# Index keys in split products, paired narrow products and masks as a gate row in a hybrid encoder layer

## The chip, the cores and the metric

The kernel runs on 8 cores of one Trainium2 chip. All cores run one program on their own inputs and exchange nothing. Time is the device time in microseconds of the slowest core, from the first to the last instruction and what the launch adds around it; lower is better.

## The reference

One streaming step of one encoder layer. The part that the change touches, cut to what matters:

```python
xn = rmsnorm(x, attn_pre_norm);  h = xn @ w_in      # columns: g_q g_k g_v g_low(16) g_r a_q a_k a_v i_q(4x64) i_k(64) i_w(4) gates
log_a = log_sigmoid(g_low @ w_gla_gate_up + b_gla_gate) / 16          # GLA decay, 4 heads x 128
# gated linear attention: per-token recurrence S_t = diag(a_t) S_{t-1} + k_t^T v_t, o_t = q_t S_t
# sparse attention: keys chosen per query by an index score
dots = einsum('bqhd,bld->bqhl', q_idx, kidx_all)
index_score = einsum('bqh,bqhl->bql', w_idx * IDX_SCALE, relu(dots))
_, sel = top_k(where(admissible, index_score, -inf), topk)
# then softmax attention over the selected keys, merge of both branches, and a convolutional FFN
```

Shapes: a prompt of 512 frames of 1024 features, a sample stream of 64 frames with 128 cached ones, all in float32. Returned are both outputs, the new keys, values and index keys, the final recurrence state and the last convolution frames.

## The kernel before

Cores 0 to 6 take 126 frames each of the prompt (128 columns with two frames of halo), core 7 the sample. A core recomputes what it needs of the keys of all 512 frames (`xg[:, k, N:]`, feature-major, 8 panels of 128 features) and of its own 128 frames (`xg[:, k, 0:N]`, normalized in `xn`). All weights stream through a ring of 1 MB panels (`slot`, four slots in the first half of the kernel), each holding 16 units of 128x128. SyncE issues every panel's load once the panel before it in the slot has been used.

There are two kinds of products. Plain float32 ones (`project`, `whole`, and the products written out by hand) issue two MATMUL instructions each. Split ones (`keys_of`, `split`) write weights and frames as hi + lo in the fp32r format: ScalarE rounds a row of 8 units to `row_hi` (`hi(name, first, end)`) or a panel of frames to `xg_hi`, VectorE subtracts it from the original (`lo`, `xg_lo`), and TensorE takes three products, hi x hi, hi x lo, lo x hi, one MATMUL instruction each.

All order is written out by hand, one block for each engine, and semaphores link them. `FILLS` numbers every use of the eight PSUM banks; `open_bank` waits until a bank's earlier contents have been read, `close_bank` tells that it is full. TensorE's order at the front, with the lines of the profile:

- warm-up products on a tile of ones (L1106), the sum of squares of the own frames by a ones matrix (`ssq_own`, L1114)
- `low_own`: the first `il` weights (64 index-key columns, 16 low-rank gate columns) on the own frames (L1119); `iq`: the index queries (L1034)
- `il`: index keys and low-rank gate of all 512 frames, plain, 16 instructions (L1126); it needs frames multiplied by the norm gain (`gained`, L658)
- `ssq`: the sum of squares of the 512 frames (L1132), from which ScalarE makes the inverse roots `rs`; `iw`: the index head weights, 8 products of 4 columns (L1137)
- `keys_of("gk", 0)`: GLA keys of head 0 (L1048, L1050, L1054); the index dots of 4 heads, 64 partitions deep (L1146); `gk` 1 to 3
- `z0` to `z3`: low-rank gate times `w_gate_up`, 16 partitions deep, for the prefix (L1154), and `z_own` for the own frames (L1157)
- `ak`, `av` (split), then `aq`, `gq` (L1034) and `gr` (L1087), plain; transposes of values and keys (L1170, L1176); then logits (L1182), and sums over frames (L1188 to L1190), and the rest of the layer.

ScalarE squares the four arriving pieces of the frames (L432), then makes the eight `xg_hi` (L428), `row_hi` (L411), `rs`, and the copies out of PSUM. VectorE multiplies the gain in, adds the squares, makes `xg_lo`, and evacuates the GLA keys with both inverse roots multiplied in (`keys_of_head`). It runs 16 rounds of top-8 on the index score, applies the masks (`prefix`, `own_mask`) to the gates, and takes the scans.

## Time and profile before

| | |
|---|---|
| time, median of 2 runs | 349.55 us (348.86 to 350.23) |
| the profiled execution: its time | 350.52 us |
| its span, slowest core (core 5) | 348.7 us |
| spans of cores 0 to 7 | 346.4, 343.6, 346.9, 342.9, 340.7, 348.7, 344.6, 343.4 us |
| busy on core 5 | PE 329.0, DVE 238.8, ACT 173.4, POOL 15.8 us |
| moved by DMA, core 5 | 81.97 MB |

The profile is of one execution. PE is TensorE's matmul row, PEld its weight loads, DVE VectorE, ACT ScalarE, POOL GpSimd, SP SyncE. A span is from the first to the last instruction of a core.

### The profile page before, as it was taken

How to read it: one execution, taken by the hardware profiler on the slowest of the kernel's cores; microseconds unless marked ns; L12 is line 12 of the kernel's file. 1: busy time of each engine (PE TensorE's matmuls, PEld its weight loads, DVE VectorE, ACT ScalarE, POOL GpSimd, SP SyncE). 2: the span in 40 equal slices, each digit the busy share in tenths (PEclk: the TensorE clock that was granted, in tenths of full speed). 3: DMA queues.
4: the chain of work that ended last, by engine and by line, in shares of the span. 5: the costliest groups of instructions: out<-in, count | busy, mean ns of one | idle time of the engine just before them, and what ended most of it. 6: DMA issues, size and time to landing. Idle time of an engine off the chain costs nothing.

```text
span 348.7 us, 4839 instructions; the slowest of 8 cores (340.7 to 348.7 us)
## 1 busy us (share of the span) xinstructions
PE 329.0 (94%) x1866; PEld 270.5 (78%) x1866; DVE 238.8 (69%) x415; ACT 173.4 (50%) x288; POOL 15.8 (5%) x44
## 2 busy tenths in 40 slices
PE   5799999999999999999989997999999999999992
PEld 5738687799556688569966785789999999997881
DVE  2199999999819966676072966745645565589983
ACT  3189403705439462674474763463333423568942
POOL 1030000001000000000010000000001000030000
PEclk9698998799999999999999996999999999999998
DMA  6999803058993009997385498759999999889801
GB/s 191 300 350 342 295 2 122 5 178 280 300 325 121 0 11 295 320 337 239 125 230 194 161 308 261 269 206 279 365 330 327 345 349 321 298 305 322 334 2 60
DMA packets 14167, 81.97 MB, mean 235 GB/s; under 512 B 1616, under 2 KB 2912, under 8 KB 5312
## 3 DMA queue, kind: packets, MB, share of 16 engines
q1 hardware_dynamic: 12512, 75.20, 64.5%
q0 software_dynamic: 1488, 6.45, 5.1%
q8 instruction: 15, 0.25, 0.3%
q14 instruction: 8, 0.07, 0.1%
q10 hardware_dynamic: 144, 0.01, 0.0%
HBM read 79.86 MB, written 1.79 MB: 234 GB/s over the span
## 4 chain that ended last, share of the span: by engine, by line
PE 76%; DMA 10%; ACT 7%; DVE 5%; issue 1%; SPq 1%; DVEq 0%; ACTq 0%
PE ps L1034 27%; PE ps L1074 6%; PE ps L1069 6%; PE ps L1070 5%; DMA slot<-weights 5%; DMA xg<-x_keys_t 5%; PE ps L1048 4%; PE ps L1087 4%; PE ps L1050 4%; ACT row_hi L411 3%; PE ps L1054 3%; PE ps L1250 3%; PE ps L1256 2%; PE ps L1272 2%; DVE slot_lo L652 2%; PE ps L1188 1%
## 5 line engine op out<-in xcount | busy, mean ns | idle before, releaser
L652 DVE TENSOR_TENSOR slot_lo<-slot,row_hi 128x1024 fp32r<-128x1024 f32 x72 | 84.5, 1219 | 22.6 <-ACT row_hi L411 22.5
L411 ACT ACTIVATE row_hi<-slot 128x1024 fp32r<-128x1024 f32 x72 | 71.7, 1055 | 23.6 <-DMA slot<-weights 22.1
L1034 PE MATMUL ps<-x1t,slot 128*128 128x128 f32 x704 | 79.0, 275 | 0.0
L1034 PEld LDWEIGHTS ps<-x1t,slot 128*128 128x128 f32 x704 | 78.8, 192 | 0.1
L621 ACT ACTIVATE hc<-hbuf,small_sb 128x128 f32<-128x128 f32 x44 | 18.1, 483 | 22.9 <-DVE hbuf L966 22.9
L1048 PE MATMUL ps<-xg_hi,row_hi 128*128 128x512 f32 x48 | 21.7, 453 | 0.0
L976 DVE SCALAR_TENSOR_TENSOR hc<-hbuf,small_sb,hc 128x128 f32<-128x128 f32 x44 | 12.5, 346 | 12.8 <-ACT hc L621 12.8
L1050 PE MATMUL ps<-xg_lo,row_hi 128*128 128x512 f32 x48 | 21.0, 437 | 0.0
L1034 PEld LDWEIGHTS ps<-xn,slot 128*128 128x128 f32 x160 | 18.3, 194 | 0.1
L1034 PE MATMUL ps<-xn,slot 128*128 128x128 f32 x160 | 18.3, 276 | 0.0
L1069 PE MATMUL ps<-row_hi,u_hi 128*128 128x512 f32 x44 | 17.2, 392 | 0.0
L1070 PE MATMUL ps<-row_hi,u_lo 128*128 128x512 f32 x44 | 17.1, 389 | 0.0
L652 DVE TENSOR_TENSOR hbuf<-ps,root_row 128x512 f32<-128x512 f32 x11 | 7.6, 691 | 11.4 <-PE ps L1034 11.4
L606 ACT ACTIVATE hc<-hc 128x256 f32<-128x256 f32 x11 | 4.6, 417 | 20.8 <-DVE hc L981 20.8
L1074 PE MATMUL ps<-slot_lo,u_hi 128*128 128x512 f32 x44 | 13.7, 392 | 0.6 <-DVE slot_lo L652 0.6
L1087 PE MATMUL ps<-slot,xn 128*128 128x512 f32 x32 | 13.9, 592 | 0.0
L1069 PE MATMUL ps<-row_hi,xn_hi 128*128 128x512 f32 x32 | 13.0, 407 | 0.8 <-ACT row_hi L411 0.7
L1048 PEld LDWEIGHTS ps<-xg_hi,row_hi 128*128 128x128 f32 x48 | 10.6, 221 | 3.4 <-issue 1.0
L981 DVE SCALAR_TENSOR_TENSOR hc<-hbuf,small_sb,hc 128x128 f32<-128x128 f32 x44 | 12.5, 347 | 0.4
L1070 PE MATMUL ps<-row_hi,xn_lo 128*128 128x512 f32 x32 | 12.5, 391 | 0.0
L1050 PEld LDWEIGHTS ps<-xg_lo,row_hi 128*128 128x128 f32 x48 | 10.6, 220 | 2.3
L1054 PE MATMUL ps<-xg_hi,slot_lo 128*128 128x512 f32 x48 | 11.9, 389 | 0.0
(243 smaller groups left out, 575.8 us busy)
## 6 DMA issues: line engine op xcount, KB each, us to landing
slot<-weights SPq DMA_DIRECT2D x68, 1024.0 KB, 7.3
xg<-x_keys_t SPq DMA_DIRECT2D x4, 512.0 KB, 15.0
x_rows_sb<-x_rows POOLq DMA_DIRECT2D x1, 1536.0 KB, 19.1
gains_sb<-gains POOLq DMA_DIRECT2D x2, 512.0 KB, 9.7
cache_sb<-cache POOLq DMA_DIRECT2D x1, 768.0 KB, 12.0
small_sb<-small SPq DMA_DIRECT2D x1, 730.5 KB, 17.0
xg<-x_own_t SPq DMA_DIRECT2D x2, 256.0 KB, 3.8
s_in<-state POOLq DMA_DIRECT2D x1, 512.0 KB, 4.8
```

Of the source, the lines that this page charges most:

```text
L411: nc.scalar.activation(row_hi[:, r % HI_SLOTS, :], panels[slot][:, c], ACT.Copy).then_inc(sem("hi_made"), 1)
L621: ins = nc.scalar.activation(hc[:, i % 2, c, :], hbuf[:, i % 2, c, HALO:], ACT.Identity, scale=sm("cw2")[:, b:b + 1], bias=sm("cb")[:, b:b ...
L652: return nc.vector.tensor_tensor(out, a, b, op)
L976: ins = nc.vector.scalar_tensor_tensor(out=hc[:, i % 2, c, :], in0=h[:, c, 1:1 + N], scalar=sm("cw1")[:, b:b + 1], in1=hc[:, i % 2, c, :], ...
L1034: ins = pe.matmul(ps[:, BANK[name], w * c:w * c + w], unit(un), x(i), start=(i == 0), stop=(i == k - 1))
L1048: pe.matmul(bank(fill), w, xg_hi[:, k, frames], start=(k == 0), stop=False)
L1050: pe.matmul(bank(fill), w, xg_lo[:, k, frames], start=False, stop=False)
L1054: ins = pe.matmul(bank(fill), w, xg_hi[:, k, frames], start=False, stop=(k == KD - 1))
L1069: pe.matmul(bank(f"{name}{q}"), x_hi[:, k, :], w, start=(k == 0), stop=False)
L1070: pe.matmul(bank(f"{name}{q}"), x_lo[:, k, :], w, start=False, stop=False)
L1074: ins = pe.matmul(bank(f"{name}{q}"), x_hi[:, k, :], w, start=False, stop=(k == rows - 1))
L1087: ins = pe.matmul(bank(f"{name}{q}"), x(k), unit(u_ + 4 * q, n=4), start=(k == 0), stop=(k == KD - 1))
```

## The change

- The `il` weights get a split row. ScalarE makes its hi part ahead of the frames (`hi("il", 0, 1)`), VectorE its lo part, and `il` becomes 24 single-instruction products: hi x hi and lo x hi for each feature panel, then `ssq`, then the eight hi x lo. The four `iw` columns and a second copy of the 16 low-rank columns sit in the unused columns of the same unit, so `low_own` yields them too; the eight `iw` products become one transpose.
- The gain is no longer multiplied into the frames in place. ScalarE's `xg_hi` and VectorE's `xg_lo` take it as a scale. ScalarE now squares a piece and makes its two `xg_hi` before it goes to the next piece; `hi("gk", 0, 1)` comes ahead of the last piece.
- The index dots are paired: heads 0 and 2 read index keys from partitions 0 to 63, heads 1 and 3 a copy in partitions 64 to 127 (`il_high`). They stand between the hi and the lo products of `gk1`, no longer after `gk0`.
- `z0` and `z1`, `z2` and `z3` are paired too, partitions 64 and 96 on. The first pair stands between hi and lo of `gk3`, the second after it, `z_own` between hi and lo of `ak`. The prefix and own masks become a 17th row: 1e30 where a frame is masked, loaded by two small GpSimd DMAs (one more for the own frames); two VectorE multiplications go.
- The GLA keys leave PSUM as one plain ScalarE copy for each head. The roots, transposed by `key_scales` (three products of one partition and four columns), scale the transposed keys `krem_hi` and `krem_lo` instead; the own keys take theirs in one VectorE multiplication.
- Cached keys are 128 columns wide instead of 512, `own_mask` and `w_iw` leave the small inputs. Warm-up is 20 products instead of 12, and 6 more follow `ssq_own`.

The diff, cut to its core:

```diff
-WARM_UP = 12
+WARM_UP, WARM_AGAIN = 20, 6
...
+            filled(pool, "iw")
+            pool.dma_start(low_own[LOW_AT[0] + RANK:LOW_AT[0] + GATE_ROWS, :], masked_d[:, GSEQ:]).then_inc(sem("masked_loaded"), 16)
             pool.wait_ge(sem("kidx_ready"), 1)
+            for at_row in LOW_AT:
+                pool.dma_start(il[at_row + RANK:at_row + GATE_ROWS, 0:GSEQ], masked_d[:, 0:GSEQ]).then_inc(sem("masked_loaded"), 16)
...
+            hi("il", 0, 1)
             for q in range(4):
+                if q == 3:
+                    hi("gk", 0, 1)
                 act.wait_ge(sem(f"xt{q}_loaded"), 16)
                 nc.scalar.activation(sq[:, 2 * q:2 * q + 2, :], xg[:, 2 * q:2 * q + 2, N:], ACT.Square, scale=D ** -0.5).then_inc(sem("sq_ready"), 1)
-            for k in range(KD):
-                frames_hi(k)
-            hi("gk", 0, 1)
+                for k in (2 * q, 2 * q + 1):
+                    nc.scalar.activation(xg_hi[:, k, :], xg[:, k, :], ACT.Copy, scale=sm("gpre")[:, k:k + 1]).then_inc(sem("xg_hi_made"), 1)
...
+            def keys_of_head(h):
+                filled(act, f"gk{h}")
+                nc.scalar.activation(gkp[:, h, :], bank(f"gk{h}"), ACT.Copy).then_inc(emptied(f"gk{h}"), 1)
...
-                nc.scalar.activation(krem_hi[:, j, :], bank(f"kt{j}"), ACT.Copy).then_inc(emptied(f"kt{j}"), 1)
+                nc.scalar.activation(krem_hi[:, j, :], bank(f"kt{j}"), ACT.Copy, scale=rst[:, j, 0:1]).then_inc(emptied(f"kt{j}"), 1)
...
+            def frames_lo(k):
+                dve.wait_ge(sem("xg_hi_made"), k + 1)
+                nc.vector.scalar_tensor_tensor(out=xg_lo[:, k, :], in0=xg[:, k, :], scalar=sm("gpre")[:, k:k + 1],
+                                               in1=xg_hi[:, k, :].bitcast(F32), op0=ALU.mult, op1=ALU.subtract).then_inc(sem("xg_lo_made"), 1)
...
+            lo("il", 0, 1)
             for q in range(4):
-                gained(q)
+                dve.wait_ge(sem("sq_ready"), q + 1)
                 ins = tt(sq[:, 2 * q, :], sq[:, 2 * q, :], sq[:, 2 * q + 1, :], ALU.add)
+                if q < 3:
+                    frames_lo(2 * q)
+                    frames_lo(2 * q + 1)
...
-                tt(gk[:, h, :], bank(f"gk{h}", N), rso[:, :], ALU.mult)
-                tt(kp[:, h, :], bank(f"gk{h}")[:, N:], rs2[:, :], ALU.mult).then_inc(emptied(f"gk{h}"), 1)
...
-            link(tt(zb[:, :, :], zb[:, :, :], prefix[:, :].unsqueeze(1).to_broadcast([P, GH, GSEQ]), ALU.mult))
-            link(tt(zo[:, :, :], zo[:, :, :], sm("own_mask").unsqueeze(1).to_broadcast([P, GH, N]), ALU.mult))
...
+            link(tt(gk[:, :, :], gkp[:, :, 0:N], rso[:, :].unsqueeze(1).to_broadcast([P, GH, N]), ALU.mult))
...
+            warm("low_own", WARM_AGAIN)
...
-            for k in range(KD):
-                pe.wait_ge(sem("xg_ready"), k + 1)
-                ins = pe.matmul(ps[0:ID + RANK, BANK["il"], :], unit(UNIT0["il"] + k, width=ID + RANK), xg[:, k, N:], start=(k == 0), stop=(k == KD - 1))
+            for k in range(KD):
+                pe.wait_ge(sem("xg_hi_made"), k + 1)
+                pe.matmul(bank("il"), row_hi[:, 0, P * k:P * k + P], xg_hi[:, k, N:], start=(k == 0), stop=False)
+                pe.matmul(bank("il"), panels_lo[slot][:, c.start + P * k:c.start + P * k + P], xg_hi[:, k, N:], start=False, stop=False)
             pe.wait_ge(sem("sq_summed"), 1)
...
+            for k in range(KD):
+                xg_lo_made(pe, k)
+                ins = pe.matmul(bank("il"), row_hi[:, 0, P * k:P * k + P], xg_lo[:, k, N:], start=False, stop=(k == KD - 1))
...
+            close_bank("iw", pe.transpose(ps[0:N, BANK["iw"], 0:32], low_own[r, :], sm("ident")[r, r]))
...
+            def index_dots():
+                emptied_by(pe, "iq", 1)
+                pe.wait_ge(sem("il_high_ready"), 1)
+                for h in range(IH):
+                    keys = (il if h % 2 == 0 else il_high)[ID * (h % 2):ID * (h % 2) + ID, :]
+                    open_bank(f"dots{h}")
+                    close_bank(f"dots{h}", pe.matmul(ps[0:N, BANK[f"dots{h}"], :], iq[ID * (h % 2):ID * (h % 2) + ID, h // 2, :], keys, start=True, stop=True))
+            def key_scales():
+                pe.wait_ge(sem("rs2_ready"), 1)
+                open_bank("rst")
+                for j in range(GT):
+                    ins = pe.matmul(bank("rst")[:, 4 * j:4 * j + 4], rs2[0:1, P * j:P * j + P], ones[0:1, 0:4], start=True, stop=True)
+                close_bank("rst", ins)
...
+            keys_of("gk", 0, recurrent)
+            keys_of("gk", 1, recurrent, between=index_dots)
+            key_scales()
+            pe.wait_ge(sem("masked_loaded"), 48)
+            keys_of("gk", 2, recurrent)
+            keys_of("gk", 3, recurrent, between=lambda: decays(0, 1))
+            decays(2, 3)
+            keys_of("ak", 0, attended, between=own_decays)
+            keys_of("av", 0, attended)
```

## Rows read from the trace of the kernel before

**Rows 1.** The page: busy time of each engine, share of the span, instructions.

```profile
PE 329.0 (94%) x1866; PEld 270.5 (78%) x1866; DVE 238.8 (69%) x415; ACT 173.4 (50%) x288; POOL 15.8 (5%) x44
```

**Rows 2.** The chain that ended last, core 5: start us, us, what.

```profile
3.79 15.85 DMA xg<-x_keys_t
...
25.74 1.12 PE ps L1132 x2
26.86 1.81 PE ps L1137 x16
28.67 0.63 PE ps L1048
...
33.91 1.81 PE ps L1054 x8
35.73 3.63 PE ps L1146 x8
...
55.94 2.77 PE ps L1154 x8
58.71 1.34 PE ps L1157 x8
60.05 0.72 PE ps L1048
...
66.61 1.83 PE ps L1054 x8
...
73.88 14.29 PE ps L1034 x128
...
116.03 1.92 PE ps L1182 x8
```

**Rows 3.** Timeline of ScalarE: start us, us, instruction, idle before and releaser.

```profile
16.19 1.06 ACT L432 ACTIVATE sq<-xg 128x1024 f32<-128x1024 f32 x1 [7.42 <-DMA xg<-x_keys_t]
...
21.01 1.06 ACT L432 ACTIVATE sq<-xg 128x1024 f32<-128x1024 f32 x1 [0.29 <-DMA xg<-x_keys_t]
...
21.98 5.11 ACT L428 ACTIVATE xg_hi<-xg 128x640 fp32r<-128x640 f32 x8
...
31.33 2.95 ACT L411 ACTIVATE row_hi<-slot 128x1024 fp32r<-128x1024 f32 x3
```

**Rows 4.** ScalarE groups by shape, 100 to 127 us: busy us, mean ns, idle.

```profile
L508 ACT ACTIVATE mt_hi<-ps,small_sb 128x512 fp32r<-128x512 f32 x8 | 5.6, 694 | 6.9 <-PE ps L1190 6.9
...
L504 ACT ACTIVATE krem_hi<-ps 128x512 fp32r<-128x512 f32 x3 | 1.6, 616 | 0.0
```

**Rows 5.** Timeline of VectorE: start us, us, instruction, idle before and releaser.

```profile
22.16 0.88 DVE L658 TENSOR_SCALAR xg<-xg,small_sb 128x512 f32<-128x512 f32 x2
...
103.62 1.88 DVE L652 TENSOR_TENSOR krem_lo<-ps,krem_hi 128x512 fp32r<-128x512 f32 x3 [8.88 <-ACT krem_hi L504]
```

**Rows 6.** Timeline of TensorE, two successive products behind the index dots.

```profile
39.28 0.50 PE L1048 MATMUL ps<-xg_hi,row_hi 128*128 128x512 f32 x1
39.62 0.40 PE L1050 MATMUL ps<-xg_lo,row_hi 128*128 128x512 f32 x1
```

**Rows 7.** Stretches of core 5: busy PE, PEld, DVE, ACT, POOL; granted clock, DMA share, GB/s.

```profile
11.00:14.00 3.00, 3.00 (x15) 3.00 (x16) 0.00 (x0) 0.00 (x0) 0.00 (x0) 0.50 0.95 277
...
29.00:31.00 2.00, 2.00 (x6) 1.52 (x6) 2.00 (x4) 1.93 (x6) 0.00 (x0) 0.50 1.01 323
...
60.00:65.00 5.00, 5.00 (x13) 3.94 (x13) 4.79 (x12) 4.77 (x8) 0.00 (x0) 0.50 0.01 2
```

**Rows 8.** Two stretches of core 0, the same columns.

```profile
26.00:32.00 6.00, 6.00 (x33) 4.92 (x34) 6.00 (x9) 5.91 (x12) 0.00 (x0) 1.00 1.01 330
...
60.00:66.00 6.00, 6.00 (x16) 4.65 (x16) 5.76 (x14) 5.83 (x10) 0.00 (x0) 0.55 0.00 1
```

**Rows 9.** DMA: the issue of the frame rows, then its size and us to landing.

```profile
23.80 0.53 POOL L346 DMA_DIRECT2D x_rows_sb<-x_rows x1
...
x_rows_sb<-x_rows POOLq DMA_DIRECT2D x1, 1536.0 KB, 19.1
```

**Rows 10.** The page: GB/s moved in each of 40 slices of 8.7 us.

```profile
GB/s 191 300 350 342 295 2 122 5 178 280 300 325 121 0 11 295 320 337 239 125 230 194 161 308 261 269 206 279 365 330 327 345 349 321 298 305 322 334 2 60
```

More of the change, by code:

```diff
@@ L762, in _ @@
                 emptied_by(dve, name, 1)
[L763 removed]
+                tt(out[:, 0:PAST], out[:, 0:PAST], cache[:, i, :], ALU.add).then_inc(sem(f"{name}_ready"), 1)
             dve.wait_ge(sem("xn_hi_made"), 1)
@@ L1036, in project, with keys_of_hi @@
                 close_bank(name, ins)
-            def keys_of(name, row, frames):
-                r = ROW0[name] + row if name == "gk" else ROW0[name]
-                slot, c = row_slot(r)
+            def keys_of_hi(name, row, frames):
+                r = ROW0[name] + row
                 fill = ROW_ENDS[r]
@@ L1050, in keys_of, with keys_of_lo @@
                     pe.matmul(bank(fill), w, xg_lo[:, k, frames], start=False, stop=False)
+            def keys_of_lo(name, row, frames):
+                r = ROW0[name] + row
+                slot, c = row_slot(r)
+                fill = ROW_ENDS[r]
                 lo_made(pe, r)
@@ L1055, in keys_of @@
                 close_bank(fill, ins)
+            def keys_of(name, row, frames, between=lambda: None):
+                keys_of_hi(name, row, frames)
+                between()
+                keys_of_lo(name, row, frames)
             def split(name, x_hi, x_lo, wait=lambda k: None):
@@ L1138, in _ @@
-            close_bank("iw", ins)
-            keys_of("gk", 0, slice(0, N + GSEQ))
-            emptied_by(pe, "iq", 1)
-            pe.wait_ge(sem("kidx_ready"), 1)
-            for h in range(IH):
-                open_bank(f"dots{h}")
-                close_bank(f"dots{h}", pe.matmul(ps[0:N, BANK[f"dots{h}"], :], iq[:, h, :], il[0:ID, :], start=True, stop=True))
-            for h in range(1, GH):
-                keys_of("gk", h, slice(0, N + GSEQ))
-            low = slice(ID, ID + RANK)
@@ L1151, in _ @@
-            emptied_by(pe, "low_own", 1)
-            for h in range(GH):
-                open_bank(f"z{h}")
-                close_bank(f"z{h}", pe.matmul(bank(f"z{h}", GSEQ), sm("w_gate_up")[low, DK * h:DK * h + DK], il[low, 0:GSEQ], start=True, stop=True))
-            open_bank("z_own")
-            for h in range(GH):
-                ins = pe.matmul(blocks("z_own")[:, h, :], sm("w_gate_up")[low, DK * h:DK * h + DK], low_own[low, :], start=True, stop=True)
-            close_bank("z_own", ins)
@@ new lines, in low_rows, with decays, own_decays @@
+            def low_rows(h):
+                return slice(LOW_AT[h % 2], LOW_AT[h % 2] + GATE_ROWS)
+            def decays(*heads):
+                for h in heads:
+                    open_bank(f"z{h}")
+                    close_bank(f"z{h}", pe.matmul(bank(f"z{h}", GSEQ), sm("w_gate_up")[low_rows(h), DK * h:DK * h + DK], il[low_rows(h), 0:GSEQ],
+                                                  start=True, stop=True))
+            def own_decays():
+                open_bank("z_own")
+                for h in range(GH):
+                    ins = pe.matmul(blocks("z_own")[:, h, :], sm("w_gate_up")[low_rows(0), DK * h:DK * h + DK], low_own[low_rows(0), :],
+                                    start=True, stop=True)
+                close_bank("z_own", ins)
```

151 lines of the change are left out of this document (75 added, 76 removed), and 2 rows, old and new, of the table FILLS.

## The prediction, made before the changed kernel was run

> **What bounds the kernel now.** I read the page's busy times first: TensorE is busy for 329.0 of the slowest core's span, VectorE and ScalarE for much less [rows 1]. That only points, so I read the chain that ended last, in order of time. It leaves the DMA of the 512 frames at 19.64 us (3.79 + 15.85), crosses ScalarE and VectorE to the sum-of-squares product at 25.74, and from there it is TensorE's own order past 88 us [rows 2]. Everything that the change touches ends before that. So it is worth what it moves the start of `aq` (L1034, 73.88 us, [rows 2]).
>
> Does a gain there reach the end? The stream of weights could take it back. Slices 14 and 15 (113 to 131 us) moved 0 and 11 GB/s [rows 10]: the ring was full and waited for TensorE, so the later stages are timed from TensorE and not from an absolute moment. VectorE idled 8.88 us before `krem_lo` [rows 5], so nothing on its side holds up the stage at 103 us either, if it isn't made later by that much. I carry the front's difference to the end one to one.
>
> The third view is the granted clock by stretches. It was 0.50, TensorE's 1.2 GHz level, in 11 to 14, 29 to 31 and 60 to 65 us on core 5 [rows 7]. The chain gives its price. `gk0`'s first 16 products took 28.67 to 33.91 = 5.24 us [rows 2], while products of that form at the 2.4 GHz level take 1.81 / 8 = 0.226 each [rows 2], 3.62 for 16: 1.62 lost. `ak`'s took 60.05 to 66.61 = 6.56, so 2.94 lost. Before the first came the `iw` products of 4 columns, before the second the gate products of 16 partitions, with TensorE busy throughout both. Core 0 kept 1.00 in 26 to 32 us and fell to 0.55 in 60 to 66 [rows 8]: the first loss is a matter of luck, the second was on every core.
>
> **The change part by part** (core 5; + is later).
>
> *The front, up to `gk0`.* ScalarE starts at 16.19 on the first piece. It now has squares and `xg_hi` in turn, so the last square ends after 4 squares, 6 `xg_hi` and the `gk0` row: 4 x 0.98 (the spacing of 1024-element activations, 2.95 / 3, [rows 3]) + 6 x 0.64 (5.11 / 8, [rows 3]) + 0.98 = 8.74. The scale from a column costs 694 - 616 = 78 ns each [rows 4], 0.47 for six, between zero and that. The end is 25.4 instead of 21.01 + 1.06 = 22.07 [rows 3]. VectorE took 3.67 from there to `ssq` at 25.74 [rows 2], with two gain multiplications of 0.4 in spacing (0.88 for the pair, [rows 5]) that go: 2.87 remain, and `ssq` starts at 28.3. It takes 1.12 [rows 2], the eight hi x lo products 1.81, and the transpose that replaces the 1.81 us of `iw` [rows 2] about two instructions of 0.113: `gk0` starts at 31.4, against 28.67. That is **+2.8**, though the change removes 7 us of plain `il` products: those ran while the frames arrived and while ScalarE worked, so the new ones are hidden there and the old ones were too. Between zero scale cost and none of the VectorE saving this term is +2.3 to +3.6.
>
> *Index dots.* They took 3.63 for 8 instructions of 64 partitions. The nearest row is the logits of four heads, also 8 instructions of 64 partitions by 512 columns but alternating partition halves: 1.92 [rows 2]. **-1.7**. The `il_high` copy is hidden behind `gk1`'s hi products (3.6 us), and costs some 0.6 if ScalarE is late.
>
> *Gate products.* Prefix and own took 2.77 + 1.34 = 4.11 [rows 2]. Paired at the dots' ratio (1.92 / 3.63) the prefix takes 1.47; `z_own` isn't paired, 8 x 0.112 (14.29 / 128, [rows 2]) = 0.89 at the full clock. **-1.75**. No row shows 17-partition pairs; the ends are no pairing (-0.45) and a full half (-1.8).
>
> *`key_scales`.* Three products of 4 columns, six instructions of 0.113 (1.81 / 16, [rows 2]): **+0.7**, and nothing hides it. No row shows products of one partition; from 0.2 to 1.0.
>
> *Changes of array shape.* Behind the dots the first full product stands 0.34 us from the next (39.28 to 39.62, [rows 6]) instead of 0.226: 0.11 for a change of depth. Before there are four changes, after it twelve (transpose, dots, scales, two pairs, `z_own`, in and out): 8 x 0.11 = **+0.9**, from 0 to 1.5. The Trainium skill, TensorEngine Tiling (Key Properties), says that switching the tiling mode, not merely the tile, drains TensorE; that speaks against cutting the narrow products into five places, and the trace agrees by its 0.11. Were it nothing, the sum would be 0.9 us better.
>
> *Off the path.* VectorE loses four evacuations, two mask multiplications and most of three cache additions, and gains one multiplication; ScalarE takes four copies of 0.6 in a stretch where it idled. The wider warm-up runs while TensorE waited anyway for sums and weights. `low_own` and `iq` may end earlier, but the frames arrive when they do. The longer hold of slot 0 (until `il` is full at 31, not 25) delays panel 4, whose first reader is `av` after 60 us; slices 5 to 7 moved 2, 122 and 5 GB/s [rows 10], so there is room. All zero, and if the cover were gone the largest would be ScalarE's copies, 2.4.
>
> Sum without the clock: 2.8 - 1.7 - 1.75 + 0.7 + 0.9 = **+0.95**. The rebuilt order alone is slightly slower. The gain must come from the clock: 1.62 + 2.94 = 4.56 us are there to be saved.
>
> *The clock.* Second spell: the narrow stretch of 4.1 us is cut into 0.75, 0.75 and 0.9, with 1.8 and 3.6 us of full products between. Nearest row: the dots of 64 partitions, 3.63 us between full products, didn't lower it. I take the 2.94 as saved. First spell: I expect it to get worse. From 18 to 27 us the plain `il` products kept TensorE busy; now 16 products of 0.226 (3.6 us) are spread over 9 us at the pace of `xg_hi`, with gaps of up to 2 us while ScalarE squares and makes a row. I expect a clock of 1.2 GHz when `ssq` starts at 28.3. Behind a start of dense work the low level lasted from 10.85 to past 14 us, and from 60.05 to past 65 us [rows 7]; I take 4.5 us, which costs half of that, 2.25, in `ssq`, the hi x lo products and `gk0`. Clock together: -4.56 + 2.25 = -2.3. The Trainium skill, TensorE: Matmul & The Clock Gate (HAM oscillation), describes the same: bursts with waits between them return to the half rate. That rule would leave this forecast standing and makes the first rival less likely.
>
> **Total: +0.95 - 2.3 = -1.4 us** on the profiled execution, 350.5 to 349.1. It lay 1 us above the median of the runs shown, 349.55, so the median comes to 348.1.
>
> **The rivals.**
>
> *The clock holds through the bursts.* For it: on core 0 it stayed at 1.00 through `ssq` and the 4-column `iw` products [rows 8]; and the new warm products may have it up early. Against it: the gaps are longer than any before 26 us. It gives 0.95 - 4.56 = -3.6, 345.9.
>
> *The clock falls twice (the slower side).* Place: `ssq` to `gk0`, and again `ak` after the two gate pairs, which hold 34 of 128 partitions and stand only 1.8 us apart. For it: the `iw` products, 1.81 us long, were enough on core 5. The price is the longest spell at the front, 5.7 / 2 = 2.85, and the 2.94 kept: 0.95 - 4.56 + 2.85 + 2.94 = +2.2, 351.7. It decides the sign as soon as the low spells together pass 7.2 us (half of that is 3.6).
>
> *The masks arrive late.* `gk2` now waits for three small GpSimd DMAs that queue behind the frame rows, which were issued at 23.80 and landed at 42.9 [rows 9]; behind that wait stands all of TensorE. `gk2` comes at about 45. The cache is 0.58 MB smaller, so the rows land sooner. If it does bite it costs 1 to 3 us, 350.
>
> *The change doesn't save where it says.* Pairing doesn't overlap at 17 partitions: +1.3, 349.4, inside the range.
>
> **How the numbers follow.** Forecast 0.45, clock holds 0.27, clock falls twice 0.15, late masks 0.05, the rest (no pairing, something unseen) 0.08. The range goes from the second case with the unknown costs at their good ends (345.9 - 1.4) to the third: 344.5 to 351.6. A measurement of this kernel tells about 2% (7 us) from no change, and every case lies within it: faster 0.03, within 0.94, slower 0.03.
>
> **What would show it.** Right: `ssq` starts near 28 and `gk0` near 31; the dots take 1.9; the granted clock is 0.5 around 28 to 32 and 1.0 from 55 to 70; `aq` starts near 72.5 on the slowest core. Wrong: `ssq` before 27 (then the ScalarE sum is mis-sized), a TensorE wait before `gk2` or for `il_high`, a DMA wait after 75 us that was not there, or stages after `aq` that change their length.

## The result, and the profile after

| | before | after |
|---|---|---|
| time, beside each other on one chip | 350.63 us median | 350.62 us median |
| ratio of undisturbed runs | | 1.0046, 95% interval 1.0026 to 1.0065 |
| mean span over all cores and undisturbed runs | 343.9 us | 346.8 us |
| standard deviation of the spans | 2.5 us | 1.5 us |
| mean span of the slowest core | 347.4 us | 348.8 us |
| the profiled execution: time, slowest span | 350.52, 348.7 us | 350.01, 347.9 us |

In both medians some runs are contained in which one die ran at a lower clock; the ratio and the means leave them out. The spans of before are those of its 21 runs beside experiment 1, since only times are kept of those beside this result; on that chip the changed kernel (`after_again`) has 346.7, 1.5 and 348.5 us in the same three rows. The changed kernel is 1.6 us slower (0.0046 x 350), within the 2% that I called the limit, inside the range, and on the other side of the forecast of 1.4 us faster. The two profiled executions alone would have said 0.5 us faster: that of before was an unlucky one, its slowest core 1.3 us above the mean of slowest cores.

The numbers in brackets name the group of rows of before that shows the same view. The page's busy row of after [rows 1]:

```profile
PE 328.1 (94%) x1893; PEld 269.9 (78%) x1893; DVE 232.5 (67%) x399; ACT 176.9 (51%) x292; POOL 17.0 (5%) x47
```

The chain that ended last, core 2, start us, us, what [rows 2]:

```profile
2.82 13.85 DMA xg<-x_keys_t
...
24.90 0.94 ACT sq L442
25.84 0.73 ACT xg_hi L444
26.62 0.80 PE ps L1151
28.69 2.06 PE ps L1155 x2
30.75 2.76 PE ps L1158 x8
...
43.17 1.92 PE ps L1175 x8
45.09 2.06 PE ps L1068 x8
47.14 0.76 PE ps L1201 x6
...
51.82 1.87 PE ps L1068 x8
...
57.42 0.84 PE ps L1185 x4
...
60.33 0.84 PE ps L1185 x4
...
65.10 1.08 PE ps L1192 x8
...
73.80 14.29 PE ps L1043 x128
```

`ssq` starts at 28.69 (forecast 28.3), the dots take 1.92 (1.9), and the chain enters `aq` at 73.80 (72.5). But `ssq` takes 2.06, not 1.12, and the eight hi x lo products 2.76, not 1.81. The reason stands in the stretches of this core (busy PE, PEld, DVE, ACT, POOL, then granted clock, DMA share, GB/s) [rows 7]:

```profile
17.00:23.00 6.00, 3.92 (x8) 1.92 (x8) 5.17 (x7) 6.00 (x8) 0.89 (x2) 0.66 1.01 338
23.00:28.00 5.00, 3.46 (x7) 2.24 (x8) 3.97 (x7) 4.29 (x6) 1.90 (x4) 0.50 0.98 331
28.00:31.00 3.00, 3.00 (x6) 1.19 (x5) 3.00 (x4) 0.21 (x1) 0.00 (x0) 0.50 1.02 322
60.00:65.00 5.00, 5.00 (x22) 3.24 (x20) 4.76 (x12) 2.48 (x5) 0.00 (x0) 1.00 0.00 0
```

and of core 0 [rows 8]:

```profile
20.00:26.00 6.00, 4.62 (x10) 2.23 (x8) 5.01 (x7) 6.00 (x8) 2.79 (x5) 0.57 1.01 345
60.00:66.00 6.00, 6.00 (x29) 4.34 (x30) 5.73 (x13) 2.64 (x6) 0.00 (x0) 1.00 0.00 0
```

TensorE is busy for 3.92 of 6 us, in bursts behind ScalarE's `xg_hi`, and the granted clock is 0.50 through `ssq` and most of the hi x lo products, up to 32.6 us. At 60 us it is 1.00 where before it was 0.50 and 0.55. All eight cores show both: 3.4 to 13.6 us of low clock at the front (9.4 in the mean over the eight cores, which I call the mean core from here on; before, 3.4 us on three cores and next to nothing on five), none at 50 to 75 us (before 3.4 or 6.8 us, 5.1 on the mean core).

ScalarE's turns at the front, from its timeline [rows 3]:

```profile
16.68 1.06 ACT L442 ACTIVATE sq<-xg 128x1024 f32<-128x1024 f32 x1 [4.83 <-DMA xg<-x_keys_t]
17.65 1.53 ACT L444 ACTIVATE xg_hi<-xg,small_sb 128x640 fp32r<-128x640 f32 x2
```

Its scaled copy out of PSUM, from the groups by shape [rows 4]:

```profile
L524 ACT ACTIVATE krem_hi<-ps,rst 128x512 fp32r<-128x512 f32 x3 | 1.8, 699 | 0.0
```

VectorE's timeline behind it [rows 5]:

```profile
103.64 2.07 DVE L794 SCALAR_TENSOR_TENSOR krem_lo<-ps,rst,krem_hi 128x512 fp32r<-128x512 f32 x3 [8.41 <-ACT krem_hi L524]
```

A scale from a column makes it 699 against 616 ns, 83 ns more where I had taken 78, and a pair of `xg_hi` takes 1.44 us in the chain. VectorE still waits 8.41 us before `krem_lo`. The first two products behind the scales, 0.34 us apart as those behind the dots before [rows 6]:

```profile
47.83 0.50 PE L1056 MATMUL ps<-xg_hi,row_hi 128*128 128x512 f32 x1
48.17 0.39 PE L1058 MATMUL ps<-xg_lo,row_hi 128*128 128x512 f32 x1
```

The landing of the frame rows, issued at 24.37 us, last column [rows 9]:

```profile
x_rows_sb<-x_rows POOLq DMA_DIRECT2D x1, 1536.0 KB, 12.8
```

The slices of the page [rows 10]:

```profile
GB/s 179 294 341 320 213 62 121 1 132 304 299 296 179 0 3 274 320 336 227 171 230 194 161 296 268 274 210 274 336 316 339 333 351 366 317 325 298 324 0 61
```

The rows landed 6 us sooner than before, TensorE waited for no mask, and the ring ran full again in slices 14 and 15 (0 and 3 GB/s).

**Where the time went.** These are the means of the same starts over all eight cores of a profile (us from the start of the span):

| | `gk0` | `gr` | pv | state products | end | low clock, us, at 16 to 75 / 177 to 236 |
|---|---|---|---|---|---|---|
| before | 28.5 | 86.9 | 178.8 | 223.8 | 344.6 | 6.5 / 2.6 |
| after | 32.9 | 87.2 | 179.3 | 225.8 | 347.2 | 9.4 / 3.8 |
| filled | 31.7 | 86.0 | 178.1 | 224.3 | 345.7 | 0 / 3.0 |
| old_front | 27.9 | 83.6 | 175.7 | 222.2 | 343.6 | 2.1 / 3.4 |
| padded | 32.4 | 86.1 | 178.4 | 224.6 | 345.6 | 9.0 / 3.0 |
| before_shifted | 28.2 | 86.8 | 178.9 | 222.8 | 344.1 | 5.3 / 0 |
| interleaved | | 81.2 | 173.3 | 218.9 | 340.4 | 1.7 / 2.1 |

Here pv is the start of the value products (L1324 in the changed kernel) and the state products are those of L1367. `gr` follows `aq` and `gq` at a fixed distance, 14.29 us behind the start of `aq`. `padded`, `before_shifted` and the others are explained with the experiments. The front loses 4.4 us up to `gk0`, wins 4.1 of them back up to `gr`, and then the mean core loses another 2.3 us in stages that the change doesn't touch: 1.5 between pv and the state products, 0.6 behind them.

### The profile page after: what moved, and what is told of

The parts are those of the page before. It is cut to its first block, busy times and chain, and to the rows that moved or that the text cites. A ratio compares the mean times of both kernels' runs of the same rounds, so it can differ in the third digit from the quotient of the medians.

```text
span 347.9 us, 4872 instructions; the slowest of 8 cores (346.6 to 347.9 us)
## 1 busy us (share of the span) xinstructions
PE 328.1 (94%) x1893; PEld 269.9 (78%) x1893; DVE 232.5 (67%) x399; ACT 176.9 (51%) x292; POOL 17.0 (5%) x47
## 4 chain that ended last, share of the span: by engine, by line
PE 77%; DMA 9%; ACT 8%; DVE 3%; issue 1%; SPq 1%; DVEq 0%; ACTq 0%
PE ps L1043 27%; PE ps L1094 6%; PE ps L1089 6%; PE ps L1090 6%; DMA slot<-weights 5%; DMA xg<-x_keys_t 4%; PE ps L1107 4%; PE ps L1056 3%; PE ps L1068 3%; PE ps L1058 3%; ACT row_hi L424 3%; PE ps L1302 3%; PE ps L1308 2%; PE ps L1324 2%; ACT xg_hi L444 1%; PE ps L1234 1%
## 5 line engine op out<-in xcount | busy, mean ns | idle before, releaser
L672 DVE TENSOR_TENSOR slot_lo<-slot,row_hi 128x1024 fp32r<-128x1024 f32 x73 | 85.8, 1219 | 21.6 <-ACT row_hi L424 21.5
L424 ACT ACTIVATE row_hi<-slot 128x1024 fp32r<-128x1024 f32 x73 | 73.2, 1056 | 24.5 <-DMA slot<-weights 22.7
L1056 PE MATMUL ps<-xg_hi,row_hi 128*128 128x512 f32 x48 | 19.3, 402 | 0.0
L1058 PE MATMUL ps<-xg_lo,row_hi 128*128 128x512 f32 x48 | 18.9, 394 | 0.0
L1126 PE MATMUL ps<-ones 128*128 128x128 f32 x72 | 10.8, 317 | 1.0 <-POOL ones L343 1.0
L1107 PEld LDWEIGHTS ps<-slot,xn 128*128 128x128 f32 x32 | 6.0, 190 | 7.2 <-issue 7.2
```

Source lines behind the costliest of these rows:

```text
L424: nc.scalar.activation(row_hi[:, r % HI_SLOTS, :], panels[slot][:, c], ACT.Copy).then_inc(sem("hi_made"), 1)
L672: return nc.vector.tensor_tensor(out, a, b, op)
L1056: pe.matmul(bank(fill), w, xg_hi[:, k, frames], start=(k == 0), stop=False)
L1058: pe.matmul(bank(fill), w, xg_lo[:, k, frames], start=False, stop=False)
L1107: ins = pe.matmul(bank(f"{name}{q}"), x(k), unit(u_ + 4 * q, n=4), start=(k == 0), stop=(k == KD - 1))
```

## The experiments

**1. Halves, gaps, narrow products** (one chip, before at 349.39 us beside them). `old_front` is the changed kernel with the front of before: plain `il`, gain multiplied in place, `gk0`'s row last. Its warm-up, pairing, masks and scales are those of the change.

```diff
-            hi("il", 0, 1)
...
-                    nc.scalar.activation(xg_hi[:, k, :], xg[:, k, :], ACT.Copy, scale=sm("gpre")[:, k:k + 1]).then_inc(sem("xg_hi_made"), 1)
+            for k in range(KD):
+                act.wait_ge(sem("xo_gained"), 1)
+                act.wait_ge(sem("xg_ready"), k + 1)
+                nc.scalar.activation(xg_hi[:, k, :], xg[:, k, :], ACT.Copy).then_inc(sem("xg_hi_made"), 1)
```

> The changed kernel with its front put back: plain il products on frames multiplied by the gain in place, four squares first and then the eight xg_hi, the gk0 row behind them; everything from the iw transpose on as changed. Theory 1 (the rebuilt front lost 4.4 us at gk0, the tail won 3.9): gk0 starts at 28 us instead of 33, the clock keeps 1.00 until then, aq starts 4 to 5 us earlier than in the changed kernel, ratio to before 0.986 to 0.992. Rival (the loss lies behind 180 us, where the changed kernel's stage up to the e products took 1.5 us longer on average, whatever the front does): gk0 and aq come earlier but the end gains only half, ratio 0.993 to 1.000.

Measured: 0.9936 of before, interval 0.9912 to 0.9960. The new tail alone gains 2.2 us on the slowest core. The changed kernel on the same chip (`after_again` below) has means of 350.6 us against 346.95 here, so the new front costs 3.6 us. `gk0` came at 28 as expected, but `gr` (and with it `aq`) only 3.6 us earlier on the mean core, not 4 to 5, and the ratio lies in the rival's range: the late loss is in this kernel too (experiment 4).

`filled` puts warm-up products into the gaps between the `il` products:

```diff
+                warm("ssq", {0: 7, 2: 5, 4: 4, 6: 10}.get(k, 0))
                 pe.wait_ge(sem("xg_hi_made"), k + 1)
...
+            warm("ssq", 3)
```

> The changed kernel with 7, 5, 4, 10 and 3 warm-up products on ones (bank of ssq) in the gaps of the il products. Theory 1 (half of the front's loss is the clock that falls between the bursts): clock 1.00 through 18 to 32 us, gk0 starts at 31.0 instead of 32.9, ratio to before 0.998 to 1.000. Rival (the front's loss is only ScalarE's chain, the clock is not on the path): gk0 stays at 32.5 to 33.5, ratio 1.004.

Measured: 0.9997 (0.9974 to 1.0020), inside the range of theory 1. Two stretches of its core 2:

```profile
23.00:28.00 5.00, 4.95 (x32) 3.83 (x31) 3.97 (x7) 4.29 (x6) 1.59 (x4) 1.00 0.99 311
28.00:31.00 3.00, 3.00 (x15) 2.16 (x14) 3.00 (x4) 1.12 (x2) 0.00 (x0) 1.00 1.02 327
```

With TensorE busy the clock stays at 1.00 on all cores from 16 to 72 us, and `gk0` starts at 31.7, no longer 32.9. From `gk0` to `gr` it takes 54.3 us, to the tenth what the changed kernel takes. So the low clock of the front costs 1.2 us, not 2.25 as forecast, and the other 3.2 us of the later `gk0` are not of the clock.

`after_again` is the changed kernel once more.

> The changed kernel itself, on the same chip as the others. Ratio 1.002 to 1.007; gk0 near 33, and from its start to the start of aq 40.2 us on every core. If the stage from pv to the e products is again 46.6 us on average (45.0 before), the later loss is of the kernel; if it is 45 it was of that execution.

Measured: 1.0037 (1.0014 to 1.0060), as expected. The stage from pv to the state products took 46.7 us in its profile, so the late loss wasn't one of a single execution of the changed kernel.

`narrow_together` undoes both things that were done to the gate products: all heads on the same partitions, and one block behind `gk3`.

```diff
-                return slice(LOW_AT[h % 2], LOW_AT[h % 2] + GATE_ROWS)
+                return slice(LOW_AT[0], LOW_AT[0] + GATE_ROWS)
...
-            keys_of("gk", 3, recurrent, between=lambda: decays(0, 1))
-            decays(2, 3)
-            keys_of("ak", 0, attended, between=own_decays)
+            keys_of("gk", 3, recurrent)
+            decays(0, 1, 2, 3)
+            own_decays()
+            keys_of("ak", 0, attended)
```

> The changed kernel with z0 to z3 unpaired (all on partitions 64 on) and z_own behind them, in one stretch after gk3. Theory 1: the clock falls at the stretch as before the change and ak is slow again; from gk0 to aq 43 to 46 us instead of 40.2 (1.2 us of pairing, minus 0.9 of fewer changes of shape, plus 2 to 3 us of clock), ratio to before 1.011 to 1.016. Rival (the clock spell of before came from something else than the narrow stretch): 40.5 us, ratio 1.005.

Measured: 1.0125 (1.0096 to 1.0154), as theory 1 had it; from `gk0` to `aq` it was 42.7 us, a little under the 43 that were its lower end. The block in the timeline of TensorE, core 2:

```profile
58.20 2.84 PE L1185 MATMUL ps<-il,small_sb 17*128 17x384 f32 x8
60.88 1.05 PE L1192 MATMUL ps<-low_own,small_sb 17*128 17x128 f32 x8
```

and the stretch in which it ends:

```profile
60.00:65.00 5.00, 5.00 (x19) 3.81 (x18) 4.79 (x10) 4.45 (x9) 0.00 (x0) 0.68 0.00 2
```

The clock fell here, and on all eight cores.

**2. Which of the two keeps the clock?** `paired_together` has the second part of that diff alone, `single_spread` the first alone.

> The changed kernel with both gate pairs and `z_own` in one block behind `gk3`, paired as in the change: 6 changes of array shape are left out. Theory (what keeps the clock is that the narrow products are cut up, and how long they take together decides): the block is 1.7 + 1.7 + 1.1 = about 4.0 us long, nearly that of before (4.1), so the clock falls at about 60 us on most cores, costs 1.7 or 3.4 us, and the time is 1.003 to 1.009 of before. Rival (the pairing keeps the clock, or the block is short enough by it): no spell, the shape changes saved, 0.2 us each, so 1 us faster than the changed kernel: 1.000 to 1.003.

> The changed kernel with all four prefix gate products on the same partitions, so that no two can run side by side, but in the changed kernel's places. Theory (cutting keeps the clock, pairing saves a little): each pair takes 1.4 instead of 0.84 us of spacing, 1.1 us more in all, no spell at 60 us: 1.006 to 1.010 of before. Rival (the pairing keeps the clock): a spell of 3.4 us on most cores, 1.7 us more: 1.010 to 1.016.

The chain of core 2 of `paired_together`:

```profile
58.53 1.49 PE ps L1185 x8
60.02 0.88 PE ps L1192 x8
```

its clock behind that:

```profile
60.00:65.00 5.00, 5.00 (x28) 4.13 (x26) 4.76 (x11) 4.86 (x10) 0.00 (x0) 1.00 0.00 2
```

and the same two views of `single_spread`:

```profile
56.15 1.48 PE ps L1185 x4
...
59.69 1.48 PE ps L1185 x4
```

```profile
60.00:65.00 5.00, 5.00 (x20) 3.31 (x18) 4.79 (x10) 2.20 (x5) 0.00 (x0) 1.00 0.00 0
```

Cutting up is enough by itself: unpaired but cut up, no core fell, and none did in the profiles of the changed kernel. Pairing by itself is enough on most cores: in one block, 2.4 us long (1.49 + 0.88), one core of eight fell here, and two and three of eight in two later kernels with the same block (`interleaved_warm` and `interleaved_padded`, at 54 to 55 us). Unpaired in one block, 3.7 us long and more, the clock fell on all eight cores of `narrow_together` and on 28 of 32 in the four profiles of the old order (before three times and `before_shifted`). My theory for `paired_together` was wrong: I had put its block at 4.0 us. It reaches `gr` 53.8 us after `gk0`, the changed kernel 54.3, so the cutting costs 0.5 us, and with paired products it only spares some cores the spell; unpaired costs 1.3 us (55.6). The means were 350.2 us (3 runs) and 351.6 us (3 runs), beside a single run of before at 348.82 us, so there is no ratio with an interval.

**3. The pause before `out`.** Another low spell stood at 204 to 222 us in all six profiles taken up to then, on five to eight cores. `late_warm` is `old_front` with `KEEP_WARM = {"mgt0": 14, ...}` for 4.

> The kernel with the old front and the new tail (0.9936 of before), with 14 warm products instead of 4 ahead of `out`, where TensorE waits 1.8 us for the merged rows and the clock is at 0.50 for 3.4 us on seven of eight cores at 208 to 216 us. Theory (the wait brings that spell, on every kernel of this case, and its price is half its length): no spell there, 1.7 us saved and 3.4 on cores that have two units, less up to 0.3 us of warm products that outlast the wait: 0.987 to 0.990. Rival (the spell comes from the narrow products or would only move, or the weight stream takes the gain back): 0.992 to 0.996.

> The kernel with the old front, the new tail and 14 warm products ahead of `out`, once more, since the runs beside it left no interval: 345.9 median then. Theory as before: 0.987 to 0.991 of before, no low clock behind 200 us. Rival: 0.992 to 0.996.

Measured: 0.9907 (0.9869 to 0.9944) in the second try, 345.7 and 345.8 us as the means of both, against 346.95 of `old_front`. Stretches of core 2 of `old_front`, then of `late_warm`:

```profile
205.00:209.00 4.00, 1.69 (x12) 1.24 (x10) 3.87 (x6) 2.12 (x4) 0.00 (x0) 1.00 1.03 328
209.00:213.00 4.00, 3.62 (x10) 2.72 (x11) 2.27 (x7) 1.63 (x3) 0.00 (x0) 0.57 0.70 258
```

```profile
205.00:209.00 4.00, 3.44 (x29) 2.97 (x28) 3.06 (x7) 1.47 (x4) 0.00 (x0) 1.00 0.94 309
209.00:213.00 4.00, 3.57 (x16) 2.92 (x17) 2.22 (x6) 1.40 (x3) 0.00 (x0) 1.00 0.85 264
```

The spell is gone on all 16 cores of both profiles, and it is on all 16 of the two later kernels with 14 warm products just named. With 4 it stands on most cores of most profiles, though on one core alone in `single_spread` and on none in `before_shifted`. The gain is 1.2 us on the slowest core and not 1.7, so the ratio lies at the upper end of the range of the second try and above that of the first. The stage now takes 45.1 us, a little more than the 44.9 that `old_front` shows once half of its low-clock time is taken off. Over the runs the mean core gained only 0.3 to 0.5 us (342.9 to 342.6 and 342.4): what strikes some cores only counts most on the slowest.

**4. Is the late loss one of that execution?** Two more profiles of before.

> The kernel before, once more, for a second profile of it. In all five profiles of kernels with the new code the stretch from the values of the sparse branch (pv) to the state products behind `out` took 46.2 to 46.8 us on the mean core, in the one profile of before 45.0, though nothing of the change lies there. Theory (this was that one execution: fewer cores met the low clock at 204 to 222 us, and the weights came luckily): 45.8 to 46.6 here. Rival (cores that run in step crowd the weight stream, so it belongs to the changed kernel): 44.8 to 45.4. Both expect the second low clock spell at 60 to 70 us on all eight cores, the first on some, and a spread of more than 4 us between the spans of the cores.

> The kernel before, a third profile, since in the second one four cores ran at a lower clock. The stretch from pv to the state products, less half the low-clock time in it, took 43.7 us on the mean core in the first profile and 44.2 on the four undisturbed cores of the second, against 44.4 to 45.0 in the kernels with the new code. Theory (it varies from execution to execution and isn't of the change): 44.2 to 45.0. Rival (it belongs to the kernel): 43.4 to 44.0.

In both, some cores (four and two) had a granted clock of 0.81 over most of the first 182 us. On the others, four and six, pv to state products, less half the low-clock time, took 44.2 and 43.5 us; in the first profile it was 43.8, in the two of the changed kernel 44.6. The rival holds: some 0.8 us belong to the kernel. What both theories took for granted failed: in each of the two profiles one core had no spell at 60 us. TensorE's waits in this stage sum to 3.7, 4.0 and 3.4 us in the profiles of before and to 4.4 in both of the changed kernel, more of it for `mg` and `mg_lo`. That is 0.7 us of it.

**5. Real work in the gaps.** If 16 quick products wait for ScalarE's pace, those of `gk0` can stand between them. `interleaved` makes `gk0`'s row before the frames arrive and `gk1`'s ahead of the roots (and `il_high` one step earlier on ScalarE):

```diff
             for k in range(KD):
                 pe.wait_ge(sem("xg_hi_made"), k + 1)
...
+                pe.matmul(bank("gk0"), row_hi[:, 1, P * k:P * k + P], xg_hi[:, k, keys], start=(k == 0), stop=False)
...
+                pe.matmul(bank("gk0"), panels_lo[gslot][:, g.start + P * k:g.start + P * k + P], xg_hi[:, k, keys], start=False, stop=False)
...
+            gk0_rest(0, 1, 2, 3)
             pe.wait_ge(sem("sq_summed"), 1)
...
             close_bank("il", ins)
+            close_bank("gk0", gk0_rest(4, 5, 6, 7))
```

> The changed kernel, with the products of `gk0` placed into the gaps that `il` leaves: ScalarE makes the row of `gk0` before the frames arrive, and TensorE takes hi x hi and lo x hi of `il` and `gk0` together for each feature panel, then the rest of both around `ssq`; the row of `gk1` is made ahead of the roots. Theory (the front is late because 16 quick products wait for ScalarE's pace with nothing between, so real work put there comes free, and it keeps the clock): `gk1` starts at 31.5 to 33.5 us instead of 38.4, `aq` comes 4.5 to 6.5 us earlier, 0.984 to 0.991 of before. Rival (index keys become the bound: roots, copies and the dots are late, so TensorE waits for them behind the hi products of `gk1`; or the clock falls all the same): `gk1` at 33 to 35, a wait of 1 to 2 us before the dots, 0.992 to 0.998.

> The interleaved kernel with both gate pairs and `z_own` in one block behind `gk3` (that saved 0.5 us up to `gr`) and 14 warm products instead of 4 ahead of `out` (that took away the clock spell at 208 to 216 us, 0.6 to 1.1 us on the slowest core). Theory: the gains add up, 0.979 to 0.986 of before, with the clock at full speed from 66 us to the end on all cores. Rival (a stage behind, or the weight stream, sets the end): no faster than the kernel with the old front and the late warm products, 0.987 to 0.991.

The chain of `interleaved`, core 3:

```profile
24.28 0.73 ACT xg_hi L443
25.05 0.50 PE ps L1155
...
28.10 0.86 PE ps L1172 x2
28.96 1.86 PE ps L1175 x8
...
31.93 0.43 PE ps L1057
...
35.86 1.92 PE ps L1193 x8
```

`gk1` starts at 31.9, the dots follow its hi products without a wait, and `ssq` (L1172) and the hi x lo products (L1175) are back at full speed. Measured: 0.9867 (0.9822 to 0.9911), 344.5 us in the mean; with the contiguous pairs and the late warm products 0.9824 (0.9766 to 0.9882), 342.9 us. Both theories held. It is the same idea as the change's, an `il` in split products, and 6 us faster than the change: what was missing was work to put between. Warm-up products in the same gaps had brought 1.4 us (349.2 of `filled` against 350.6), so most of it is the work and not the clock. The earlier rows on ScalarE, without which the work can't stand there, were not tried apart.

**6. Five nanoseconds.** The stages behind the state products are the same code, and were 0.6 us longer (121.4 against 120.8). Groups of the `down` stage, core 1, 300 to 345 us, of before:

```profile
L1069 PE MATMUL ps<-row_hi,u_hi 128*128 128x512 f32 x44 | 17.2, 392 | 0.0
L1070 PE MATMUL ps<-row_hi,u_lo 128*128 128x512 f32 x44 | 17.1, 390 | 0.0
```

and of after:

```profile
L1089 PE MATMUL ps<-row_hi,u_hi 128*128 128x512 f32 x44 | 17.5, 397 | 0.0
L1090 PE MATMUL ps<-row_hi,u_lo 128*128 128x512 f32 x44 | 17.3, 394 | 0.0
```

From start to start these products stand 227.4 ns apart before and 232.5 after (258 pairs on three cores). The change had taken 160 columns out of the small inputs, and so moved every buffer behind them by 640 bytes, off a multiple of 256. `padded` puts 128 unused bytes there, `before_shifted` puts the same into before:

```diff
+        room(32)
         ones = tile("ones", [P, P])
```

> The changed kernel with 128 unused bytes behind the small inputs, nothing else. The change took 160 columns (640 bytes) out of the small inputs, and so every buffer behind them starts at another address, no longer a multiple of 256 bytes from the start of the ring. In the two profiles of before, fp32r products of 512 columns by the same instruction stand 227.2 to 229.6 ns apart (but for one stage of 43 pairs, 232.1), in the `down` stage 227.3; in all kernels with the new code they stand 232.1 to 233.4 ns apart, in `down` 232.6. There are 168 of them in the keys, 120 in wb, wa and out, 132 in down. Theory (the addresses make each 5 ns dearer): 227.4 again in `down`, the last 110 us of a core 0.6 us shorter (120.8 from the state products to the end instead of 121.4), the mean core 1.7 to 2.3 us faster than the changed kernel, 0.998 to 1.000 of before. Rival (the spacing comes of something else in the program, its length or order): 232.6 as before, 1.003 to 1.006.

> The kernel before with the same 128 unused bytes, which take its buffers off the multiple of 256 bytes. Theory: 232.6 ns in `down`, 121.4 us from the state products to the end, 1.004 to 1.008 of before. Rival (the addresses don't matter): 227.4 ns, 120.8 us, 0.998 to 1.002.

The first of these groups in `padded`:

```profile
L1090 PE MATMUL ps<-row_hi,u_hi 128*128 128x512 f32 x44 | 17.3, 392 | 0.0
```

and of `before_shifted`:

```profile
L1070 PE MATMUL ps<-row_hi,u_hi 128*128 128x512 f32 x44 | 17.5, 397 | 0.0
```

The price follows the addresses in both directions: with the 128 bytes `down` is as quick in the changed kernel as it was before, and as slow in `before_shifted` as in the changed kernel. `before_shifted` is at 1.0035 (1.0002 to 1.0068), below the 1.004 that I had expected but off 1. `padded` is at 1.0023 (1.0002 to 1.0044), the mean core 0.7 us faster than the changed kernel over the runs, 1.6 in the profiles; I had expected 1.7 to 2.3 and 0.998 to 1.000. One stage, the gates at 126 to 150 us, went the other way and became slower in `padded`.

> The changed kernel with 64 unused bytes in the same place, for its profile. If whole multiples of 128 bytes matter, the spacing of the products in `down` grows past 232.6 ns; if only a multiple of 256 bytes is good and all else is alike, it stays 232.6; if the addresses don't matter, 232.6 as well, and then the kernel with 128 bytes shows 232.6 too.

With 64 bytes `down` is quick and the keys are slow: none of the three outcomes that I had written down.

> The interleaved kernel with the late warm products (0.9824 of before) and the same 128 unused bytes. Theory: 1.7 to 2.3 us faster, 0.976 to 0.978 of before. Rival: 0.981 to 0.984.

Measured: 0.9798 (0.9765 to 0.9830), between the ranges of theory and rival; 342.4 us in the mean against 342.9 without the bytes. The intervals overlap widely; its mean core is 0.8 us faster.

> The changed kernel with 128 unused bytes behind the small inputs, as before, and 192 behind the new tile of transposed roots, which takes 64 bytes and so moved every buffer behind it a second time. With the first padding alone the products of the keys and of `down` were back at 227.1 and 227.5 ns, but those of the stage at 126 to 150 us had gone from 229.6 to 232.7 (before: 228.5), and the mean core gained 0.7 us only. Theory (each buffer's own address decides, those behind the roots' tile were still off): 228 to 229 in that stage, 229 to 230 in wb and wa, the mean core 1.6 to 2.3 us faster than the changed kernel, 0.998 to 1.001 of before. Rival (only the buffers of keys and `down` matter, the rest is scatter): 232 in that stage, 1.001 to 1.004.

> The interleaved kernel with the late warm products and both paddings. Theory: up to 1 us faster than with the first padding alone (0.9798): 0.976 to 0.979. Rival: 0.979 to 0.982.

These two ran with a granted clock of 0.81 over long stretches (before beside them: 368 us), so that their ratios, 1.0047 and 0.9874, tell little. The spacing can be read where the clock was 1.00. A part of the stage at 126 to 150 us on core 1 of `padded`, then of `all_padded`:

```profile
133.91 0.39 PE L1090 MATMUL ps<-row_hi,xn_hi 128*128 128x512 f32 x1
...
134.61 0.39 PE L1091 MATMUL ps<-row_hi,xn_lo 128*128 128x512 f32 x1
```

```profile
133.77 0.39 PE L1091 MATMUL ps<-row_hi,xn_hi 128*128 128x512 f32 x1
...
134.45 0.39 PE L1092 MATMUL ps<-row_hi,xn_lo 128*128 128x512 f32 x1
```

Three spacings take 0.70 us and 0.68 us. The theory of `all_padded` holds in that stage: each buffer's own address decides. The table has the spacing of the products that read `row_hi`, in ns, as means over all eight cores at a granted clock of 1.00. The second column says how many bytes past a multiple of 256, counted from the start of the ring, the buffers of the other operand begin: first those behind the small inputs (used by the keys and `down`), then those that also lie behind the 64 bytes of the transposed roots (used by the stage at 126 to 150 us). `row_hi` itself lies ahead of both and doesn't move.

| | bytes past a multiple of 256 | keys | 126 to 150 us | `down` |
|---|---|---|---|---|
| before | 0, 0 | 227.8 | 228.9 | 227.5 |
| before_shifted | 128, 128 | 232.6 | 233.8 | 232.8 |
| after | 128, 192 | 232.6 | 229.8 | 233.4 |
| padded | 0, 64 | 227.6 | 233.3 | 227.9 |
| padded_64b | 192, 0 | 233.3 | 229.1 | 229.5 |
| all_padded | 0, 0 | 227.7 | 228.0 | 228.3 |

At 0 the spacing is 227.5 to 229.1 in every row, at 64 and 128 it is 232.6 to 233.8. At 192 it is 229.5 and 229.8, but 233.3 in the keys. That also accounts for the stage that went the other way: the 128 bytes moved its buffers from 192 to 64. It isn't all: `wb` stands at 232.7 to 234.0 in all six kernels, wherever its buffers begin.

## Why the prediction was wrong, point by point

Against the forecast of -1.4 us the slowest core lost 1.6 us and the mean core of the profiles 2.6. The parts that I priced from rows came out, on the mean core and at full clock, like this.

- *Up to `gk0`*: forecast +2.8. With no low clock at all (`filled`) it is 31.7 - 28.5 = +3.2. `ssq` came at 28.7 on the core of the chain, at 28.4 on the mean one, forecast 28.3. This term was right to 0.4 us.
- *From `gk0` to `gr`*: forecast -1.7 - 1.75 + 0.7 + 0.9 = -1.85. Before it is 58.4 less half of 6.5 = 55.2, after 54.3: -0.9. In `padded` it is 53.6: -1.6. So the four terms together were right to 0.25 us, and 0.7 us were lost to the addresses (144 products x 5 ns = 0.7). One by one: dots 1.92 as forecast, scales 0.76 against 0.7, a gate pair 0.84, twice 1.68 against 1.47, `z_own` 1.08 against 0.89. The last two contain the change of shape, which the full products behind them show again (2.06 for eight, [rows 2] has 1.81). The Trainium skill, TensorEngine Tiling (Key Properties), says that a change of the tiling mode drains TensorE. The trace agrees: eight full products take 2.06 us behind a narrow stretch and 1.87 elsewhere in the same chain, and `paired_together` prices the cutting at 0.5 us.
- *The clock, -4.56 + 2.25 = -2.3*: -3.2 + 1.2 = -2.0. Both ends were sized too large, and that the errors cancel to 0.3 us is luck. I took 4.56 us from core 5 of one execution, which had both spells; only three cores of eight had the first. That the second is on every core I wrote from cores 0 and 5; it is so in that profile, and on 20 of 24 cores in the three others of the old order. The new spell I let run 4.5 us past the start of `ssq`; it ran 1.8 to 3.9 us past it, 2.9 on the mean core. Mechanism and places were right: the spell at 60 us went on all cores, and a new one came at the front.
- *"I carry the front's difference to the end one to one"*: **this is the step that failed.** At `gr` the mean core stands at -0.9 + 3.2 - 2.0 = +0.3. Then come +2.3 us that the forecast has nowhere: 0.6 from more low-clock time at 204 to 222 us (half of 3.8 - 2.6), which differs from one execution to the next (`before_shifted` had none); 0.7 from longer waits for `mg`; 0.6 from the addresses in `down` (132 products x 5 ns = 0.66); the rest, 0.4, is not assigned. Of the 4.0 us between the forecast and the mean core 2.3 are of this step; the other 1.7 stand at `gr` already, where the forecast had -1.4: 0.95 behind `gk0`, 0.4 at the front, 0.3 in the clock. So the sign was lost before the step, and most of the size in it. What I had checked for it, that the ring runs full and that VectorE waits, still held; a change of the products' own pace wasn't among the things I asked about. I had named "stages after `aq` that change their length" as what would show me wrong, and they did.
- *The core that was priced*: on core 5 the forecast held up to `gr` (88.0 before, 86.2 after: -1.8, forecast -1.4) and even to the end (348.7 and 347.3: -1.3). That is luck: in the profile of before this core had 10.2 us of low clock at 16 to 75 us and 6.8 us at 177 to 236 us, where the mean core had 6.5 and 2.6. The time of a kernel is that of whichever core was unluckiest, and the mean of that over runs lay 1.3 us below core 5 of the profile. The spells make the spread of before: less half of their time at 16 to 236 us, its spans of 340.7 to 348.7 us would be 339.0 to 341.3. The changed kernel spreads less (1.5 against 2.5 us), so the mean core lost 2.9 us over the runs, the slowest only 1.4. Which spell's absence narrows it is not shown: `narrow_together`, with the one at 60 us back on all cores, spreads by 1.2 us in its four runs. I had put the whole gain on one core and read none of the other seven beyond the clock of core 0.

The rivals: the clock didn't hold through the bursts, on any core. It fell at the front (on core 0 in two spells) and not at 60 us, so "falls twice" is out too. The masks came 7 us before they were needed (40.9 and 47.8 us on core 2). Paired products of 17 partitions do overlap: 1.49 us for eight instructions against 2.84 unpaired. Without the clock the sum at `gr` was +2.3 against the +0.95 of the forecast: 0.4 at the front, 0.7 by the addresses, 0.25 in the narrow products.

What stays open: why the waits for `mg` grew by some 0.7 us in the kernels with the new code though the stage is the same. VectorE makes `slot_lo` rows just before, and that these are late by the weights is a guess that no experiment tested. The addresses are not the reason, since the stage took 43.9 us in `before_shifted`. Open is also why `wb` doesn't follow its addresses.

## What to carry to other kernels

Price a change on the mean core as well as on the slowest, and ask of each spell of low clock on how many cores it stands: the part that strikes at random isn't all there to be saved. When the engine that bounds a stage speeds up and then waits for a slower one, put the next stage's work between: here that turned a loss of 1.6 us into a gain of 4.6. After any edit of buffer sizes compare the spacing of the commonest product in an untouched stage; if it moved, put back the old start of the buffers, modulo 256 bytes, and compare again.

## What the runs showed of the hardware that I had not expected

- The start address of a buffer changes the price of the fp32r products of 512 columns that read it: 227.5 to 229.1 ns from start to start at a multiple of 256 bytes from the start of the ring, 232.6 to 233.8 ns at 64 or 128 bytes past one, in the same instructions (the stages of the table in experiment 6; `wb` is an exception). Over the changed kernel that was 0.7 us up to `gr` and 0.6 us in `down`. The Trainium skill, SBUF — State Buffer (Operand start alignment), asks for a start at a multiple of the element size. All buffers here keep that rule, and still their speed differs by 2.3%.
- Where the clock fell, and what TensorE had done before: at the front it had run bursts between waits for ScalarE (busy for 3.92 of 6 us); before `out` it had waited 1.5 to 2.9 us; at 60 us it had been busy throughout, with products of 16 or 17 partitions in one unpaired block of 3.7 us (`narrow_together`) or 4.1 us (before). In the last case I had not expected that pairing alone would mostly keep it up: the paired block of 2.4 us lowered it on 6 of 24 cores, the unpaired ones on 36 of 40.
